# A ninth home for expert weight tiles, and an expert's scatter as three bf16 parts

## The chip, the core and the metric

One core of a Trainium2 chip runs the whole program. The metric is the device time of one execution in microseconds; the time before is the median of three runs. Engines are named as in the profile: PE is TensorE's matmuls, PEld its weight loads, DVE is VectorE, ACT is ScalarE, POOL is GpSimd and SP is SyncE, whose queue issues almost all transfers.

## The reference

One inference step of a one-layer encoder trunk on 256 prompt frames and 64 decode frames, 320 tokens of width 1024: a mixer (gated delta rule heads and latent attention heads), attention over 256 memory tokens, and a mixture of experts. The change lies in the last, which computes for the normalised rows `h`:

```
logits = h @ w_router + b_router
top_val, top_idx = top_k(logits, 4)          # 4 of 32 experts for each token
gate = softmax(top_val)
# for each expert e, on the rows that chose it:
gu  = xb @ w_gu[e] + b_gu[e]                 # 1024 -> 2048
gt  = min(gu[:, :1024], 7);  up = clip(gu[:, 1024:], -7, 7)
act = gt * sigmoid(1.702 * gt) * (up + 1)
y   = act @ w_down[e] + b_down[e]            # 1024 -> 1024
# y times its gate is added to the token's row
```

All inputs and outputs are float32. The weights of the 32 experts are 32 x 12 MiB, and each is read once.

## The kernel before, in words

The first part of the program (mixer, memory attention, router) runs up to about 400 us and is a long hand-ordered chain over all engines. The second part runs the 32 experts one after another.

**Weight tiles.** An expert has `TILES` = 6 tiles of 128 x 4096 float32 (2 MiB): four of `w_gu`, two of `w_down`. The 192 tiles are numbered in order of use, and tile `n` goes to home `n % SLOTN` of `SLOTN` = 8 homes in the on-chip memory (`slot_sb`, L265: six in the tile `weights`, one in `stream`, one in `small_weights`). SyncE issues all loads. The first eight tiles are loaded at points of the first part where their homes have come free (`first_tiles`, L511, called from L518 to L530). After them `refill` (L532) loads tile `n` once `n - 7` tiles have been used up (the semaphore `tile_used`, which TensorE raises as it finishes a tile). The refills stand in a loop over `TURN` = 4 experts, 7 passes, and the last 16 are written out (L544). TensorE's experts stand in a loop of the same `TURN` (L1783), those that are left over are written out.

**One expert** on TensorE (`expert`, L1777): `gate_up` (L1696) multiplies the 64 gathered rows by the four `w_gu` tiles, waiting for each tile to land. Between its tiles stand the three blocks of `scatter` (L1753) of the expert before. Then `gather` (L1671) fetches the rows of the next expert with bf16 products, during which ACT and DVE compute the activation (`activations`, L2358). Then `down` (L1733) transposes the activation and multiplies it by the two `w_down` tiles into the PSUM bank `PS[3]`.

**The scatter.** ACT copies `PS[3]` to `y_sb` in float32 (`copies`, L1026) and raises `y_ev`. TensorE multiplies a one-hot matrix `slotT` by `y_sb`, one block of 128 tokens at a time. The contraction has 64 rows, and the two halves of the 1024 columns sit on two halves of the partitions, so the two products of a block work on different rows of the array and write different banks:

```
for half in range(2):
    part = slice(64 * half, 64 * half + 64)
    mm(PS[bank + half][:, :], slotT[part, b * P:(b + 1) * P], y_sb[part, :])
```

A float32 product appears as two instructions in the trace. DVE then adds each result, times the token's gate, to the rows in `x3` (`accumulate`, L2368, its instruction at L2377). After the last expert the three blocks are scattered, added and stored with nothing left beside them.

Helpers record many operations under one line: L1049 is every matmul, L1052 every transpose, L610 every ACT operation, L1813 and L1817 DVE's two-tensor and scalar operations, L418 a load by `load`, L536 and L544 a refill.

Of the kernel before, what the change touches and what calls it, by code (L numbers as in the profile page):

```python
# [15 lines left out]
BF16 = mybir.dt.bfloat16  # L16
I32 = mybir.dt.int32
ALU = mybir.AluOpType
# [3 lines left out]
P = 128  # L22
# [4 lines left out]
TB = (T + P - 1) // P  # L27
# [13 lines left out]
E, TOPK, FF = 32, 4, 1024  # L41
# [47 lines left out]
def trunk_kernel(nc, x_prompt, x_sample, cache_kv_latent, cache_k_rope, state_gdn, state_conv, cache_mem_k,  # L89
# [5 lines left out]
    with ctx:  # L95
        def sb(name, cols, dt=F32, parts=P):
            return ctx.enter_context(nc.sbuf_tensor(name, [parts, cols], dt))
# [3 lines left out]
        def sem(name):  # L101

            if name not in sems:
                sems[name] = ctx.enter_context(nc.semaphore(name))
            return sems[name]
# [25 lines left out]
        W = sb("weights", 24576)  # L131
        VK = sb("stream", 12288)
        V, KV = VK[:, 0:8192], VK[:, 8192:12288]
        KT = KV[:, 2816:4096]
        RH = sb("small_weights", 6912)
        R, HM = RH[:, 0:4352], RH[:, 4352:6912]
        X = sb("x", TB * D)
        XS = sb("scaled", TB * D)
        CO = sb("const", C_N)
# [3 lines left out]
        PS = [ctx.enter_context(nc.psum_tensor(f"bank{i}", [P, 512], F32)) for i in range(8)]  # L143
# [117 lines left out]
        b3 = R[0:96, 0:1024].bitcast(BF16)  # L261


        GT, TILES, SLOTN, TURN = 4, 6, 8, 4
        slot_sb = [W[:, 4 * FF * n:4 * FF * (n + 1)] for n in range(6)] + [VK[:, 5888:9984], RH[:, 2816:6912]]  # L265

        def tile_at(n):

# [10 lines left out]

        def extra(j):  # L280

            return [(slot_sb[t], f"ld_slot{t}", j * 16 + 16 * (TILES * E // SLOTN + 1)) for t in range(TILES)]

        xparts = V[:, 0:4608].bitcast(BF16).rearrange("p (b s d) -> p b s d", b=TB, s=3)
        bdn = V[0:96, 4608:5632]
        bd3 = R[0:96, 1960:2472].bitcast(BF16)
        wr_sb = V[:, 5632:5888].rearrange("p (k n) -> p k n", k=KD)
        slotT = R[:, 1024:1024 + TB * P]
        xgT = R[:, 1408:1920].rearrange("p (k t) -> p k t", k=KD)
        gt_sb, sig_sb, up_sb = XS[:, 0:512], XS[:, 512:1024], XS[:, 1024:1536]  # L290
        act_sb = XS[:, 1536:2048]
        actT = XS[:, 2048:2560].rearrange("p (k t) -> p k t", k=4)
        y_sb = XS[:, 2560:3072]
        sel = R[0:96, 1920:1952].bitcast(BF16)
        gcur = R[:, 1952:1955]
        gate = KT[:, 0:96].rearrange("p (b e) -> p b e", b=TB)
# [119 lines left out]
        def _(sp):  # L416
            def load(dst, src, name):
                sp.dma_start(dst, src).then_inc(sem(name), 16)  # L418

            def k_major(w, k0, k1):  # L420

                return w[k0 * P:k1 * P, :].rearrange("(k p) n -> p k n", p=P)

            def b_major(a):
                return a.rearrange("(b p) n -> p b n", p=P)

            load(x3[:, 0:2, :], b_major(x_prompt[0]), "ld_x")
            load(x3[0:DEC, 2, :], x_sample[0], "ld_x")
            load(CO[:, :], consts, "ld_const")
# [24 lines left out]
            load(wmk_sb, k_major(w_mk[0], 0, KD), "ld_wmk")  # L454
            sp.wait_ge(sem("pj_ev"), ring_at("z", NZ - 1) + 1)
            load(wmv_sb, k_major(w_mv[0], 0, KD), "ld_wmv")

            sp.wait_ge(*at("lat_ready"))
            sp.dma_start(b_major(p_lat[0, 0]), cl[:, 0:2, 384:640]).then_inc(sem("st_lat"), 16)
# [40 lines left out]
            for n in range(3):  # L500
                load(braw[32 * n:32 * n + 32, :], b_gu[0], "ld_bias")

            def tile_rows(e, t, first):

                if t < GT:
                    w, k = w_gu[0, e, 2 * t * P:(2 * t + 2) * P, :], 2
                else:
                    w, k = w_down[0, e, 4 * (t - GT) * P:(4 * (t - GT) + 4) * P, :], 4
                return w.rearrange("(p k) n -> p (k n)" if first else "a (p k) n -> p (a k n)", k=k)

            def first_tiles(t0, t1):  # L511
                for t in range(t0, t1):
                    load(slot_sb[t], tile_rows(t // TILES, t % TILES, True), f"ld_slot{t}")

            sp.wait_ge(sem("st_conv"), 32)
            sp.wait_ge(sem("st_mk"), 32)
            first_tiles(2, GT)
# [9 lines left out]
            first_tiles(1, 2)  # L527
            first_tiles(TILES, TILES + 1)
            sp.wait_ge(sem("lg_mm"), TB)
            first_tiles(TILES + 1, SLOTN)  # L530

            def refill(n, i):  # L532

# [19 lines left out]
            for n in range(2 * TB):  # L553
                b, c = n // 2, 512 * (n % 2)
# [4 lines left out]
            with sp.If(n_extra > 0):  # L559
                with sp.Fori(0, n_extra) as j:  # L560
                    e = sp.value_load(xlist[0:1, bass.ds(j, 1)], min_val=0, max_val=E - 1)
# [46 lines left out]
        def _(act):  # L608
            def run(out, in_, func=ACT.Copy, **kw):
                return act.activation(out, in_, func, **kw)  # L610
# [257 lines left out]
            for step, *at_ in CHAIN[:-len(INSIDE)]:  # L868
                i = at_[0]
# [156 lines left out]
            def copies(it):  # L1026
                for i in range(2):
                    act.wait_ge(sem("actT_tr"), it * 2 + i + 1)
                    run(actT[:, 2 * i:2 * i + 2, :], PS[2 - 2 * i][:, 0:256].rearrange("p (k t) -> p k t", k=2))\
                        .then_inc(sem("actT_ev"), 1)  # L1030
                act.wait_ge(sem("tile_used"), it * TILES + TILES)
                run(y_sb, PS[3][:, :]).then_inc(sem("y_ev"), 1)

            sigmoid(0)
            copies(0)
# [11 lines left out]
        def _(pe):  # L1047
            def mm(out, lhsT, rhs, start=True, stop=True):
                return pe.matmul(out, lhsT, rhs, start=start, stop=stop)  # L1049
# [703 lines left out]
            def scatter(it, b, bank=6, free=None):  # L1753

                if b == 0:
                    pe.wait_ge(sem("y_ev"), it + 1)
                    pe.wait_ge(sem("slotT_ready"), it + 1)
                pe.wait_ge(sem("acc_done"), it * (2 * TB) + (2 * (b if free is None else free) + 1))
                for half in range(2):
                    part = slice(64 * half, 64 * half + 64)  # L1760
                    mm(PS[bank + half][:, :], slotT[part, b * P:(b + 1) * P], y_sb[part, :])\
                        .then_inc(sem("scat_mm"), 1)

            pe.wait_ge(sem("x3_part"), 2 * TB)
            gather(0, ((0, 1), (2,)))
# [37 lines left out]
        def _(dve):  # L1803
# [8 lines left out]
            def tt(out, a, b, op):  # L1812
                return dve.tensor_tensor(out, a, b, op)  # L1813
# [533 lines left out]
            def rows_in(g):  # L2347

                dve.wait_ge(sem("gather_mm"), g + 1)
                tt(xgT, PS[4][:, :].rearrange("p (k t) -> p k t", k=KD), bcast(c_ffn2, [P, KD, SLOTS], 2), ALU.mult)\  # L2350
                    .then_inc(sem("xg_ready"), 1)
# [6 lines left out]
            def activations(it):  # L2358
                dve.wait_ge(sem("gate_mm"), it + 1)
                ts(gt_sb, PS[0][:, :], LIMIT, None, ALU.min).then_inc(sem("gt_ready"), 1)  # L2360
                dve.wait_ge(sem("tile_used"), it * TILES + GT)
                ts(up_sb, PS[1][:, :], LIMIT, -LIMIT, ALU.min, ALU.max)
                dve.wait_ge(sem("sig_ready"), it + 1)
                tt(sig_sb, gt_sb, sig_sb, ALU.mult).then_inc(sem("act_ready"), 1)
                dve.wait_ge(sem("act_ready"), it * 2 + 1)
                dve.scalar_tensor_tensor(act_sb, up_sb, 1.0, sig_sb, ALU.add, ALU.mult).then_inc(sem("act_ready"), 1)

            def accumulate(it, e, second=6):  # L2368
                dve.tensor_copy(gcur, gate[:, :, bass.ds(e, 1)].rearrange("p b a -> p (b a)")).then_inc(sem("gcur_ready"), 1)
                dve.wait_ge(sem("gcur_ready"), it + 1)  # L2370
                for n in range(2 * TB):
                    b, half = n // 2, n % 2
                    rows = P if b < 2 else DEC
                    dve.wait_ge(sem("scat_mm"), it * (2 * TB) + (n + 1))
                    xx = x3[0:rows, b, 512 * half:512 * half + 512]
                    bank = (second if b == 1 else 6) + half
                    dve.scalar_tensor_tensor(xx, PS[bank][0:rows, :], gcur[0:rows, b:b + 1], xx, ALU.mult, ALU.add)\  # L2377
                        .then_inc(sem("acc_done"), 1)
# [22 lines left out]
            dve.wait_ge(sem("x3_add"), 2 * TB)  # L2401
            dve.memset(KT[:, 1209:1210], 0.0).then_inc(sem("acc_done"), 1)
            with dve.Fori(1, E) as it:
                accumulate(it - 1, it - 1)
                dve.wait_ge(sem("acc_done"), it * (2 * TB) + 1)
                rows_back(it)
                slots(it + 1, None)
                activations(it)
                select(it + 1)
                rows_in(it + 1)  # L2410
            accumulate(E - 1, E - 1, second=0)
            dve.wait_ge(sem("acc_done"), E * (2 * TB) + 1)
            n_extra = dve.value_load(xlist[0:1, 2 * LIST:2 * LIST + 1], min_val=0, max_val=LIST - 1)
            with dve.If(n_extra > 0):
                dve.wait_ge(sem("st_out"), 16 * (2 * TB))
                with dve.Fori(0, n_extra) as j:
                    e = dve.value_load(xlist[0:1, bass.ds(j, 1)], min_val=0, max_val=E - 1)
                    part = dve.value_load(xlist[0:1, bass.ds(j + LIST, 1)], min_val=1, max_val=XTRA)
                    dve.wait_ge(sem("slots_tr"), j + (E + 1))
                    slots(e, part * SLOTS)  # L2420
                    dve.wait_ge(sem("bias_mm"), j + E)
                    select(e)
                    rows_in(j + (E + 1))
                    rows_back(j + (E + 1))
                    activations(j + E)
                    accumulate(j + E, e)
                    dve.wait_ge(sem("acc_done"), j * (2 * TB) + ((E + 1) * (2 * TB) + 1))
            dve.memset(KT[:, 1210:1211], 0.0).then_inc(mark("y_final"), 1)
# [29 lines left out]
```

## Time and profile before

| what | value |
|---|---|
| runs | 1334.8, 1336.63, 1337.2 us; median 1336.63 |
| span of the profiled execution | 1334.2 us |
| PE busy | 1283.6 us (96%) |
| DVE busy, ACT busy | 459.1 us (34%), 215.0 us (16%) |
| HBM read | 436.62 MB, 330 GB/s over the span |
| chain that ended last | PE 72%, DMA 19%, SP queue 3%, DVE 3%, ACT 2% |

The time of the profiled execution itself is not listed apart from its span; the span is 0.6 us below the fastest of the three runs and 2.4 us below their median. The span runs from the first instruction to the last. A busy PE includes the modelled ends of its pipelined matmuls, so 96% does not say that PE sets the end in every stage; that is read from the chain, stage by stage.

### The profile page before, as it was taken

To read this page: it belongs to the slowest core of one execution; us is meant where nothing else is said; L and a number is where in the kernel's file an instruction comes from. 1 tells how busy PE (TensorE), PEld (TensorE's weight loads), DVE (VectorE), ACT (ScalarE), POOL (GpSimd) and SP (SyncE) were. 2 spreads that over 40 slices of the span, in tenths; PEclk is the share of its full clock that TensorE was granted. 3 is DMA by queue.
4 is the path that set the end of the run, shared out by engine and by line. 5 is a ranking of instruction groups with operands and counts; after the bars stand their busy time and mean duration, and the time that the engine had idled before them with its cause. 6 is when DMAs were issued, how large, how long until landed. Compare 5 with 4: busy or idle time off the path is not lost.

```text
span 1334.2 us, 20970 instructions
## 1 busy us (share of the span) xinstructions
PE 1283.6 (96%) x8616; PEld 585.2 (44%) x8616; DVE 459.1 (34%) x977; ACT 215.0 (16%) x573; POOL 19.5 (1%) x28
## 2 busy tenths in 40 slices
PE   5999999999999999999999999999999999999997
PEld 4577655567655333343333433333433333333332
DVE  2364234432655233332233322333322332332223
ACT  3451343640341000000000000000000000000000
POOL 0000001100000000000000000000000000000000
PEclk9999999989998999999999999999999999999999
DMA  9511010843218999999999999999999999999996
GB/s 338 210 64 62 5 29 16 288 178 134 79 70 349 429 428 426 428 428 429 428 429 427 429 427 429 428 429 428 428 429 428 429 428 429 429 429 428 427 428 251
DMA packets 48051, 440.60 MB, mean 330 GB/s; under 512 B 7635, under 2 KB 10169, under 8 KB 23334
## 3 DMA queue, kind: packets, MB, share of 16 engines
q1 hardware_dynamic: 47916, 439.90, 79.2%
q8 instruction: 33, 0.54, 0.2%
q14 instruction: 12, 0.10, 0.0%
q10 hardware_dynamic: 90, 0.06, 0.0%
HBM read 436.62 MB, written 3.33 MB: 330 GB/s over the span
## 4 chain that ended last, share of the span: by engine, by line
PE 72%; DMA 19%; SPq 3%; DVE 3%; ACT 2%; issue 1%; POOL 0%; DVEq 0%
PE bank L1049 70%; DMA weights<-in_w_gu 16%; DMA small_weights<-in_w_gu 3%; SPq L418 3%; PE bank L1052 2%; DMA gain_cols<-in_norm_ffn 1%; ACT scaled L610 1%; POOL stats L582 0%; ACT stream L610 0%; PE bank L1687 0%; DVE weights L1813 0%; DVE x L2377 0%; DVE x L2226 0%; DVE stats L2156 0%; DVE x L1813 0%
## 5 line engine op out<-in xcount | busy, mean ns | idle before, releaser
L1049 PE MATMUL bank<-weights,small_weights 128*64 128x512 f32 (+3 forms) x1632 | 376.3, 589 | 6.6 <-DMA weights<-in_w_gu 6.6
L2377 DVE SCALAR_TENSOR_TENSOR x<-bank,small_weights,x 128x512 f32<-128x512 f32 (+1 forms) x192 | 134.8, 743 | 603.8 <-PE bank L1049 603.8
L1049 PEld LDWEIGHTS bank<-weights,small_weights 128*64 128x64 f32 (+1 forms) x1632 | 117.4, 138 | 224.3 <-issue 188.8
L1049 PE MATMUL bank<-weights,scaled 128*64 128x512 f32 x768 | 170.3, 595 | 6.1 <-ACT scaled L610 6.1
L610 ACT ACTIVATE scaled<-bank 128x256 f32<-128x256 f32 (+5 forms) x153 | 58.2, 408 | 327.0 <-PE bank L1049 242.5
L610 ACT ACTIVATE scaled<-scaled 128x512 f32<-128x512 f32 x32 | 20.2, 630 | 554.5 <-DVE scaled L1817 554.5
L1049 PE MATMUL bank<-scaled,small_weights 64*128 64x512 f32 x384 | 108.1, 640 | 1.4 <-DVE x L2377 0.7
L1049 PE MATMUL bank<-small_weights 128*64 128x512 f32 (+2 forms) x488 | 105.6, 514 | 1.0 <-DMA small_weights<-in_w_gu 0.5
L1049 PEld LDWEIGHTS bank<-weights,scaled 128*64 128x64 f32 x768 | 53.8, 137 | 106.0 <-issue 98.9
L1049 PE MATMUL bank<-small_weights,weights 128*128 128x320 f32 (+3 forms) x320 | 86.7, 421 | 0.7 <-ACT small_weights L610 0.7
L1049 PEld LDWEIGHTS bank<-stream 128*128 128x128 bf16 (+1 forms) x2416 | 75.0, 100 | 27.5 <-issue 26.4
L1049 PE MATMUL bank<-stream 128*128 128x64 bf16 (+1 forms) x2416 | 79.2, 196 | 1.1 <-ACT stream L610 1.1
L1049 PE MATMUL bank<-stream,small_weights 128*64 128x512 f32 (+4 forms) x328 | 71.3, 535 | 2.6 <-DMA stream<-in_w_gu 1.3
L1049 PEld LDWEIGHTS bank<-small_weights 128*64 128x64 f32 (+2 forms) x488 | 34.2, 129 | 84.8 <-issue 80.1
L1049 PEld LDWEIGHTS bank<-small_weights,weights 128*128 128x128 f32 (+2 forms) x320 | 57.6, 192 | 25.2 <-issue 4.4
L1049 PE MATMUL bank<-weights 64*64 64x64 f32 (+5 forms) x752 | 66.5, 267 | 0.0
L1049 PEld LDWEIGHTS bank<-scaled,small_weights 64*128 64x128 f32 x384 | 29.0, 184 | 79.0 <-issue 75.9
L1049 PE MATMUL bank<-small_weights,stream 128*128 128x320 f32 (+4 forms) x212 | 56.5, 424 | 0.0
L1049 PEld LDWEIGHTS bank<-weights 64*64 64x64 f32 (+3 forms) x752 | 39.2, 145 | 22.8 <-issue 21.3
L1049 PEld LDWEIGHTS bank<-small_weights,stream 128*128 128x128 f32 (+1 forms) x212 | 37.1, 194 | 16.6 <-issue 3.1
L1049 PEld LDWEIGHTS bank<-stream,small_weights 128*64 128x64 f32 (+1 forms) x328 | 26.0, 148 | 41.2 <-issue 33.5
L1052 PE MATMUL bank<-const,scaled 128*128 128x128 f32 (+1 forms) x176 | 32.0, 311 | 5.1 <-DVE scaled L1817 2.9
(191 smaller groups left out, 847.2 us busy)
## 6 DMA issues: line engine op xcount, KB each, us to landing
weights<-in_w_gu SPq DMA_DIRECT2D x96, 2048.0 KB, 27.5
weights<-in_w_down SPq DMA_DIRECT2D x48, 2048.0 KB, 27.8
stream<-in_w_gu SPq DMA_DIRECT2D x16, 2048.0 KB, 26.7
small_weights<-in_w_gu SPq DMA_DIRECT2D x16, 2048.0 KB, 27.5
stream<-in_w_down SPq DMA_DIRECT2D x8, 2048.0 KB, 30.0
small_weights<-in_w_down SPq DMA_DIRECT2D x8, 2048.0 KB, 30.3
weights<-in_w_in SPq DMA_DIRECT2D x4, 2048.0 KB, 14.3
stream<-in_w_out SPq DMA_DIRECT2D x2, 2048.0 KB, 10.6
```

What stands on the lines that cost most here:

```text
L418: sp.dma_start(dst, src).then_inc(sem(name), 16)
L610: return act.activation(out, in_, func, **kw)
L1049: return pe.matmul(out, lhsT, rhs, start=start, stop=stop)
L1052: return pe.transpose(out, in_, ident[0:in_.shape[0], 0:in_.shape[0]])
L2377: dve.scalar_tensor_tensor(xx, PS[bank][0:rows, :], gcur[0:rows, b:b + 1], xx, ALU.mult, ALU.add)\
```

## The change

`SLOTN` becomes 9 with a new tile of 128 x 4096 float32 as the ninth home, and `TURN` becomes 3 (9 homes and 18 tiles a pass). The ninth tile is loaded in the first part, right behind `w_mv` on SyncE's queue. Refill `n` now waits for `n - 8` used tiles. The expert's output goes out of `PS[3]` as three bf16 parts: the rounded value, the rounded rest, and what is left, made by ACT, DVE, ACT and DVE in turn; the scatter multiplies each by a bf16 `slotT` and adds them up in PSUM. To find room, the activation is written over `gt_sb`, the rest over `up_sb`, and the reserve `dynamic_dma_scratch_size` is set to 1024 bytes of a partition.

```diff
+        W2 = sb("more_weights", 4 * FF)
...
-        GT, TILES, SLOTN, TURN = 4, 6, 8, 4
-        slot_sb = [W[:, 4 * FF * n:4 * FF * (n + 1)] for n in range(6)] + [VK[:, 5888:9984], RH[:, 2816:6912]]
+        GT, TILES, SLOTN, TURN = 4, 6, 9, 3
+        slot_sb = [W[:, 4 * FF * n:4 * FF * (n + 1)] for n in range(6)] + [VK[:, 5888:9984], RH[:, 2816:6912], W2[:, :]]
...
-        slotT = R[:, 1024:1024 + TB * P]
+        slotT = R[:, 1024:1024 + TB * P // 2].bitcast(BF16)
...
-        act_sb = XS[:, 1536:2048]
-        actT = XS[:, 2048:2560].rearrange("p (k t) -> p k t", k=4)
-        y_sb = XS[:, 2560:3072]
+        act_sb = gt_sb
+        actT = XS[:, 1536:2048].rearrange("p (k t) -> p k t", k=4)
+        y_rest = up_sb
+        y_part = [XS[:, 2048 + 256 * i:2304 + 256 * i].bitcast(BF16) for i in range(3)]
...
             load(wmv_sb, k_major(w_mv[0], 0, KD), "ld_wmv")
 
+            first_tiles(SLOTN - 1, SLOTN)
+
             sp.wait_ge(*at("lat_ready"))
...
-            first_tiles(TILES + 1, SLOTN)
+            first_tiles(TILES + 1, SLOTN - 1)
...
                 act.wait_ge(sem("tile_used"), it * TILES + TILES)
-                run(y_sb, PS[3][:, :]).then_inc(sem("y_ev"), 1)
+                run(y_part[0], PS[3][:, :]).then_inc(sem("y_high"), 1)
+                act.wait_ge(sem("y_rest"), it + 1)
+                run(y_part[1], y_rest).then_inc(sem("y_middle"), 1)
...
                 if b == 0:
-                    pe.wait_ge(sem("y_ev"), it + 1)
+                    pe.wait_ge(sem("y_low"), it + 1)
                     pe.wait_ge(sem("slotT_ready"), it + 1)
                 pe.wait_ge(sem("acc_done"), it * (2 * TB) + (2 * (b if free is None else free) + 1))
-                for half in range(2):
-                    part = slice(64 * half, 64 * half + 64)
-                    mm(PS[bank + half][:, :], slotT[part, b * P:(b + 1) * P], y_sb[part, :])\
-                        .then_inc(sem("scat_mm"), 1)
+                for i in range(3):
+                    for half in range(2):
+                        part = slice(64 * half, 64 * half + 64)
+                        m = mm(PS[bank + half][:, :], slotT[part, b * P:(b + 1) * P], y_part[i][part, :], i == 0, i == 2)
+                        if i == 2:
+                            m.then_inc(sem("scat_mm"), 1)
...
+            def output_parts(it):
+
+                dve.wait_ge(sem("y_high"), it + 1)
+                tt(y_rest, PS[3][:, :], y_part[0], ALU.subtract).then_inc(sem("y_rest"), 1)
+                dve.wait_ge(sem("y_middle"), it + 1)
+                tt(y_part[2], y_rest, y_part[1], ALU.subtract).then_inc(sem("y_low"), 1)
...
             with dve.Fori(1, E) as it:
+                output_parts(it - 1)
                 accumulate(it - 1, it - 1)
...
+            output_parts(E - 1)
             accumulate(E - 1, E - 1, second=0)
...
-    nc = bacc.Bacc("TRN2", target_bir_lowering=False, num_devices=1)
+    nc = bacc.Bacc("TRN2", target_bir_lowering=False, num_devices=1, dynamic_dma_scratch_size=1024)
```

## Rows read from the trace of the kernel before

**Rows 1.** Profile page, busy tenths in 40 equal slices of the span.

```profile
PE   5999999999999999999999999999999999999997
...
DMA  9511010843218999999999999999999999999996
```

**Rows 2.** Busy time by stretch: engine busy (instructions), granted clock, DMA share, GB/s.

```profile
430.00:993.00 563.00, 558.22 (x3856) 210.91 (x3852) 173.45 (x299) 37.05 (x78) 0.00 (x0) 1.00 1.01 428
...
1009.00:1300.00 291.00, 280.48 (x1914) 104.12 (x1912) 85.49 (x148) 18.86 (x40) 0.00 (x0) 1.00 1.01 428
```

**Rows 3.** Chain of waits, merged: start us, length us, what ended last.

```profile
428.82 27.28 PE bank L1049 x186
...
965.25 27.28 PE bank L1049 x186
...
1055.58 33.29 DMA weights<-in_w_gu
...
1143.60 33.36 DMA weights<-in_w_gu
```

**Rows 4.** Timeline of SyncE's queue: start us, length, transfer issued.

```profile
126.22 0.37 SPq L418 DMA_DIRECT2D weights<-in_w_mv  x1
...
186.49 0.39 SPq L459 DMA_DIRECT2D out<-stream  x1
...
414.10 4.02 SPq L536 DMA_DIRECT2D weights<-in_w_gu  x2
```

**Rows 5.** Busy time by stretch, around the early load and the first refill.

```profile
130.00:135.00 5.00, 5.00 (x88) 3.64 (x82) 3.11 (x4) 0.00 (x0) 0.00 (x0) 1.00 0.76 292
...
140.00:160.00 20.00, 19.46 (x196) 13.65 (x192) 6.70 (x19) 6.21 (x22) 0.51 (x1) 1.00 0.01 2
...
410.00:412.00 2.00, 2.00 (x14) 0.72 (x12) 1.97 (x4) 0.00 (x0) 0.00 (x0) 1.00 0.03 12
```

**Rows 6.** Timeline of all engines, the end of the last expert.

```profile
1317.19 3.65 PE L1049 MATMUL bank<-stream,scaled 128*64 128x512 f32 x16 [0.23 <-ACT scaled L610]
...
1320.67 3.60 PE L1049 MATMUL bank<-small_weights,scaled 128*64 128x512 f32 x16
...
1324.32 0.60 ACT L610 ACTIVATE scaled<-bank 128x512 f32<-128x512 f32 x1 [6.91 <-PE bank L1049]
...
1324.97 1.99 PE L1049 MATMUL bank<-scaled,small_weights 64*128 64x512 f32 x8 [0.70 <-ACT scaled L610]
...
1326.20 4.03 DVE L2377 SCALAR_TENSOR_TENSOR x<-bank,small_weights,x 128x512 f32<-128x512 f32 x6 [9.14 <-PE bank L1049]
...
1327.67 1.13 PE L1049 MATMUL bank<-scaled,small_weights 64*128 64x512 f32 x4 [0.71 <-DVE x L2377]
```

**Rows 7.** Instruction groups by form, 430 to 1325 us: busy, mean ns of one.

```profile
L1818 DVE TENSOR_SCALAR scaled<-bank 128x512 f32<-128x512 f32 x31 | 21.4, 692 | 16.8 <-PE bank L1049 16.8
...
L610 ACT ACTIVATE scaled<-scaled 128x512 f32<-128x512 f32 x31 | 19.5, 630 | 536.4 <-DVE scaled L1817 536.4
...
L1049 PEld LDWEIGHTS bank<-scaled,small_weights 64*128 64x128 f32 x374 | 28.2, 184 | 77.0 <-issue 75.5 <-ACT scaled L610 1.6
```

**Rows 8.** Timeline of TensorE around the scatter of an expert.

```profile
1294.35 0.63 PE L1049 MATMUL bank<-small_weights 96*64 96x512 bf16 x4
...
1299.29 1.13 PE L1049 MATMUL bank<-scaled,small_weights 64*128 64x512 f32 x4
...
1300.34 0.41 PE L1049 MATMUL bank<-small_weights 96*64 96x512 bf16 x2
```

**Rows 9.** Timeline and stretches: a bf16 gather at half and full clock.

```profile
405.03 4.00 PE L1049 MATMUL bank<-stream 128*128 128x64 bf16 x72 [1.05 <-ACT stream L610]
...
425.13 2.27 PE L1049 MATMUL bank<-stream 128*128 128x64 bf16 x72
...
404.00:408.00 4.00, 2.97 (x57) 3.00 (x58) 3.65 (x15) 2.17 (x5) 0.00 (x0) 0.50 1.00 426
...
1330.00:1331.00 1.00, 0.00 (x0) 0.00 (x0) 0.23 (x1) 0.00 (x0) 0.00 (x0) 0.87 0.88 283
```

More of the change, by code:

```diff
@@ L280, in extra @@
         def extra(j):
-            return [(slot_sb[t], f"ld_slot{t}", j * 16 + 16 * (TILES * E // SLOTN + 1)) for t in range(TILES)]
+            return [(slot_sb[t], f"ld_slot{t}", j * 16 + 16 * ((TILES * E - t + SLOTN - 1) // SLOTN + 1)) for t in range(TILES)]
         xparts = V[:, 0:4608].bitcast(BF16).rearrange("p (b s d) -> p b s d", b=TB, s=3)
@@ L425, in b_major, with tile_rows, first_tiles @@
                 return a.rearrange("(b p) n -> p b n", p=P)
+            def tile_rows(e, t, first):
+                if t < GT:
+                    w, k = w_gu[0, e, 2 * t * P:(2 * t + 2) * P, :], 2
+                else:
+                    w, k = w_down[0, e, 4 * (t - GT) * P:(4 * (t - GT) + 4) * P, :], 4
+                return w.rearrange("(p k) n -> p (k n)" if first else "a (p k) n -> p (a k n)", k=k)
+            def first_tiles(t0, t1):
+                for t in range(t0, t1):
+                    load(slot_sb[t], tile_rows(t // TILES, t % TILES, True), f"ld_slot{t}")
             load(x3[:, 0:2, :], b_major(x_prompt[0]), "ld_x")
@@ L501, in _ @@
                 load(braw[32 * n:32 * n + 32, :], b_gu[0], "ld_bias")
[L503 to L513, printed above, removed]
             sp.wait_ge(sem("st_conv"), 32)
@@ L2425, in _ @@
                     activations(j + E)
+                    output_parts(j + E)
                     accumulate(j + E, e)
```

## The prediction

> **What bounds the kernel now.** I read the page's 40 slices first [rows 1]: TensorE is at nine tenths nearly throughout, so its line alone says nothing, but from the 14th slice (about 434 us) the transfers are full as well and stay so. Both could set the pace of the experts, and the table of stretches [rows 2] parts them: TensorE is busy 558.2 of 563 us up to 993 us, but only 280.5 of 291 us after 1009 us, while the transfers hold 428 GB/s in both. The chain of waits [rows 3] says which one ends last. It names TensorE in one line per expert from 428.82 to 965.25 us, 20 lines in 19 steps of 28.23 us. From about 1009 us it names transfers, and equal places three experts apart (1055.58, 1143.60) are 88.02 us apart: 18 tiles, **4.89 us a tile, 29.34 us an expert**. So the transfers are the slower side throughout; TensorE lived off its lead of eight tiles until the lead was used up. The end is the stream's, and then a tail that only the last expert's work fills.
>
> How much is TensorE out of the way? At its own step the `down` of the last expert would start at 428.82 + 31 x 28.23 = 1303.95 us; it starts at 1317.19 [rows 6]. TensorE has 13.2 us in hand.
>
> **The change, part by part.** *The ninth home.* Tile 8 now comes with the first refill, issued at 414.10 us [rows 4]. Until then the transfers idle (share 0.03 at 410 to 412 us) [rows 5], and afterwards they are full to the tail. Moved behind `w_mv`, tile 8 is issued at about 126.6 us. What it is moved past on SyncE's queue: everything from the latent stores to tile 7, and all transfers of the first part after `w_mv`. Its issue costs the queue about 0.37 us, as its neighbour, and the next entry there goes out at 186.49 us, held by a wait that a late 0.37 us doesn't reach [rows 4]. Its bytes queue behind `w_mv`, in a stretch where the share falls from 0.76 to 0.01 for 20 us [rows 5]. That idle time is the cover; without it the cost would be one tile, 4.9 us, in the first part. So: nothing. The first refill, now tile 9, still waits for the first used tile, at the same 414.10 us; the stream from there has 183 tiles instead of 184. Every tile of it lands one place earlier, **-4.89 us** [rows 3]. TensorE's 13.2 us take that whole.
>
> The Trainium skill ("DMA: Bandwidth & Descriptors", "Where 436 GB/s comes from") says that for transfers from HBM the memory's share of about 358 GB/s for a core binds, below the fabric's 435. A tile of 2.10 MB would then take an estimated 5.86 us and the gain would be a microsecond larger. The trace disagrees: 428 GB/s [rows 2], so the sum keeps 4.89.
>
> *The parts of the output.* Now `PS[3]` is done at 1320.67 + 3.60 = 1324.27 us, ACT copies from 1324.32 to 1324.92, the scatter starts at 1324.97 [rows 6]: 0.70 us, with two hand-overs of 0.05. The new chain is an ACT copy out of PSUM (0.60), a DVE subtraction out of PSUM (0.69, the nearest row of 512 columns), an ACT copy in the on-chip memory (0.63) and a second subtraction (0.69) [rows 7], with five hand-overs: 2.61 + 0.25 = 2.86 us, **+2.16 us**. Neither subtraction with a bf16 operand is in the trace at this size. If both were as cheap as 0.56 and the hand-overs 0.04 I would have 2.5 us, if each step took 0.1 more, 3.3; I take the rows' value, which are of the same columns and engines.
>
> In the 31 earlier experts this chain has cover: the scatter's first block comes only after two bias products and the first tile's sixteen, some 4.9 us after `down` ends (from 1294.35, the bias, to 1299.29, with 0.71 us of waiting for the tile in it) [rows 8], so about 1.3 us remain. ACT, waiting for the first rest, has only the next sigmoid behind it; DVE, waiting twice, has `accumulate` and `rows_back` behind it, which wait for the scatter or are needed after it. If the cover were gone, each microsecond beyond it would be paid from TensorE's 1.1 us an expert first.
>
> *The scatter.* A block is four float32 instructions in 1.13 us, 1.05 from start to next start [rows 8]; the pace of such instructions is 3.48 / 16 us, so two go side by side in 0.43 [rows 6]. It becomes six bf16 instructions. Four bf16 ones of 512 columns take 0.63 us and two 0.41 [rows 8], so a pair adds 0.22: three pairs, 0.66 against 0.87, **-0.2 us** a block. In the loop that is 0.6 us an expert off TensorE, which the stream hides. In the tail DVE starts adding 1.23 us after the scatter starts and then adds without a gap for 4.03 us [rows 6], so only the first block's 0.2 counts. That these pairs overlap on row halves is not in the trace for bf16; if all six went singly, each behind its own load of 0.184 us [rows 7], a block would take 6 x (0.22 + 0.18) = 2.4 us. I take the overlap, since the float32 ones show it in the same shape.
>
> *The rest.* `accumulate`'s gate copy now stands behind the subtractions, beside the scatter: nothing. The shorter loop body has ten turns where there were seven; the steps of [rows 3] already contain turns and differ little, and TensorE isn't the bound: nothing. The two aliases and the smaller reserve add no instruction.
>
> **Sum**: -4.89 + 2.16 - 0.2 = -2.9 us, a span of 1334.2 - 2.9 = 1331.3 us. The span stands 2.4 us under the median of the runs; carried to the median, 1336.63 - 2.9 = **1333.7 us**.
>
> **The rivals.** *The clock falls in the tail.* TensorE will be idle for 2.9 us ahead of the last scatter, where it idled for 0.70. In the trace, with no product after 1327.67 + 1.13 = 1328.80, the granted clock is down to 0.87 at 1330 to 1331 us, and 0.50, the lower level of 1.2 GHz, stands at 404 to 408; there a gather of 72 products took 4.00 us against 2.27 at 2.4 GHz, 1.76 times [rows 9]. Three pairs would take 1.16 us rather than 0.66: 0.5 later for the first block. The last block may start 1.47 us after DVE's first addition and needs 1.16 + 0.37; DVE gets to it after 4 x 0.67 = 2.7, so 0.3 more. Against it: this idle stretch is short, and full work stands ahead of it. Time 1333.7 + 0.8 = **1334.5 us**, 18%. The Trainium skill ("TensorE: Matmul & The Clock Gate", "HAM oscillation") warns of just this, bursts of products parted by waits that run at the lower clock; the half-clock gather agrees that it happens in this kernel.
>
> *The stream gains nothing*, because some release of a home, not the transfers, paces it, and only the longer tail stays: 1336.63 + 2.16 - 0.2 = **1338.6 us**. The share of 1.01 all along [rows 2] speaks against it. 8%.
>
> *TensorE becomes the bound (slower).* The place is the scatter's block in the loop. The point from which it decides: 28.23 + 3 (x - 1.05) = 29.34, so x = 1.42 us. At the single-file price of 2.4 an expert would take 32.3 us, the last `down` would start at 428.82 + 31 x 32.3 = 1430 us, 113 later, and with the tail the time would be about **1453 us**. The overlapping float32 rows speak against it. 4%.
>
> **How the numbers follow.** The forecast has 70%. The runs spread over 2.4 us, so a median may stand 1.2 off either way. The cheap end of the parts' chain gives 1333.3 and less 1.2 about 1332; the clock's case plus 1.2 gives 1335.7. The range of 1332.0 to 1335.8 leaves out the last two rivals. About 0.2%, 2.7 us, is what a measurement of this kernel can tell from no change, and the forecast is just beyond it: two in three of its cases count as faster (0.46), with a third of the clock's (0.06) 0.52. Slower is the last rival and a little of the third case, 0.05. The rest, 0.43, is the same.
>
> **What would show it.** Right: transfers full from the same 414 us, the last `down` starting about 4.9 us earlier (1312.3), ACT, DVE, ACT, DVE in turn for some 2.9 us before the last scatter, blocks near 0.9 us, and the chain turning from TensorE to transfers at another expert. Wrong: a `down` at 1317, a tail chain beyond 3.3 us, blocks over 1.4 us, or `w_mv` landing late enough to hold the first part.

## The result and the profile after

The changed kernel takes 1331.4 us (median of 6 runs, 1327.0 to 1332.8) beside 1336.3 us for the kernel before in the same rounds: ratio 0.9966, 95% interval 0.9953 to 0.9978, so **4.9 us faster** where 2.9 were forecast, and 0.6 us below the range. The profiled execution took 1326.99 us, the shortest of the six, with a span of 1325.2 us.

The spans, 1334.2 and 1325.2, must not be subtracted: the two executions differ already before the experts. This is the chain of waits of the kernel after, merged (start us, length us, what ended last), as [rows 3] for the one before:

```profile
405.55 17.59 PE bank L1055 x160
424.56 26.36 PE bank L1055 x192
...
724.83 26.36 PE bank L1055 x192
...
1259.41 40.30 DMA weights<-in_w_gu
...
1306.55 7.11 PE bank L1055 x32
...
1317.38 4.04 DVE x L2392 x6
```

The first line is the first expert's first product. In the kernel before it stands at

```profile
409.81 17.59 PE bank L1049 x160
```

so 4.3 us of the spans' difference arose in the first part, which the change doesn't touch but for one load. A second profile of the changed kernel (e8, below) has this line at 410.01 us, so it is a scatter of executions. TensorE's granted clock differs there too (busy time by stretch, before and after; third number from the end, 0.86 and 0.97):

```profile
250.00:300.00 50.00, 48.75 (x225) 30.95 (x224) 19.72 (x75) 26.83 (x83) 2.01 (x2) 0.86 0.66 232
```

```profile
250.00:300.00 50.00, 48.75 (x242) 31.19 (x241) 19.71 (x75) 27.59 (x87) 2.01 (x2) 0.97 0.73 256
```

That the clock makes the difference is not shown. From here on I measure from the first expert's first product. **The stretch** from it to the start of the last `down` is 1317.19 - 409.81 = 907.38 us before [rows 6] and 1306.55 - 405.55 = 901.00 after: 6.38 us shorter, not 4.89. **The tail**, from there to DVE's first addition of the last scatter, is 9.01 us before and 10.83 after, 1.82 longer. Together -4.6 us.

The chain turns from TensorE to transfers behind 12 lines, not 20; an expert alone takes TensorE (724.83 - 424.56) / 11 = 27.30 us, not 28.23. At 1009 to 1300 us the transfers are as full as before [rows 2]:

```profile
1009.00:1300.00 291.00, 273.79 (x1980) 101.49 (x1978) 97.46 (x167) 24.96 (x50) 0.00 (x0) 1.00 1.01 429
```

The tail of the kernel after (timeline of all engines), as [rows 6]:

```profile
1313.68 0.60 ACT L614 ACTIVATE scaled<-bank 128x512 bf16<-128x512 f32 x1 [6.91 <-PE bank L1055]
1314.31 0.69 DVE L1821 TENSOR_TENSOR scaled<-bank,scaled 128x512 f32<-128x512 f32 x1 [7.97 <-ACT scaled L614]
1315.04 0.63 ACT L614 ACTIVATE scaled<-scaled 128x512 bf16<-128x512 f32 x1 [0.76 <-DVE scaled L1821]
1315.70 0.69 DVE L1821 TENSOR_TENSOR scaled<-scaled 128x512 bf16<-128x512 f32 x1 [0.69 <-ACT scaled L614]
...
1316.45 1.47 PE L1055 MATMUL bank<-scaled,small_weights 64*128 64x512 bf16 x12 [2.81 <-DVE scaled L1821]
1317.38 4.03 DVE L2392 SCALAR_TENSOR_TENSOR x<-bank,small_weights,x 128x512 f32<-128x512 f32 x6 [0.91 <-PE bank L1055]
```

ACT, DVE, ACT, DVE in turn, 2.81 us from the end of `down` at 1313.64 where it was 0.70: +2.11. DVE then starts 0.93 us after the scatter, 0.30 sooner than before.

What the stretch gained beyond a tile shows where tiles land. TensorE waits for most tiles at the end, so the starts of its blocks of sixteen products (x16, one tile) are landings. In the kernel before (timeline of TensorE):

```profile
1250.42 3.65 PE L1049 MATMUL bank<-weights,small_weights 128*64 128x512 f32 x16 [0.19 <-DMA weights<-in_w_gu]
...
1265.10 3.65 PE L1049 MATMUL bank<-weights,small_weights 128*64 128x512 f32 x16 [0.37 <-DMA weights<-in_w_gu]
...
1270.70 3.65 PE L1049 MATMUL bank<-weights,small_weights 128*64 128x512 f32 x16 [0.55 <-DMA weights<-in_w_gu]
...
1280.49 3.65 PE L1049 MATMUL bank<-small_weights 128*64 128x512 f32 x16 [0.17 <-DMA small_weights<-in_w_gu]
...
1295.70 3.65 PE L1049 MATMUL bank<-weights,small_weights 128*64 128x512 f32 x16 [0.71 <-DMA weights<-in_w_gu]
```

Three tiles at the pace of 4.89 take 14.68 us, as from 1250.42 to 1265.10. But the one tile to 1270.70 takes 5.60, and the three to 1295.70 take 15.21: two slips, 0.71 and 0.53 us. The kernel after has none: from 1255.71 its landings are 9.79, 4.90, 14.67, 4.90, 4.89 and 4.90 us apart (two, one, three, one, one and one tile); the three are

```profile
1270.40 3.65 PE L1055 MATMUL bank<-weights,small_weights 128*64 128x512 f32 x16 [0.48 <-DMA weights<-in_w_gu]
...
1285.07 3.65 PE L1055 MATMUL bank<-stream,small_weights 128*64 128x512 f32 x16 [0.36 <-DMA stream<-in_w_gu]
```

The table of transfer queues for 1200 to 1300 us has, in the kernel before only, a line of another kind:

```profile
q8 instruction: 3, 0.05, 0.2%
```

These are loads of program code, about 16 KB each (0.05 MB for 3), which the table counts on the same 16 transfer engines as the weights. The queue `q8` is TensorE's: in e5 below only TensorE's program is rearranged, and its loads go from 11 to 64. One load at 1263 to 1266 us and one at 1287 to 1289 us go with the two slips; the third, at 1248 to 1251 us, left none. From 415 to 1320 us there are 11 before and 7 after. `TURN` = 4 leaves three experts written out behind the loop, `TURN` = 3 leaves one.

### The profile page after: what moved, and what is told of

Same layout as the page of the kernel before. It is cut to its first block, busy times and chain, and to the rows that moved or that the text cites. A ratio compares the mean times of both kernels' runs of the same rounds, so it can differ in the third digit from the quotient of the medians.

```text
span 1325.2 us, 21556 instructions
## 1 busy us (share of the span) xinstructions
PE 1254.1 (95%) x8808; PEld 571.9 (43%) x8808; DVE 498.7 (38%) x1041; ACT 234.8 (18%) x605; POOL 19.4 (1%) x28
## 4 chain that ended last, share of the span: by engine, by line
PE 54%; DMA 37%; DVE 3%; SPq 3%; ACT 1%; issue 1%; POOL 0%; DVEq 0%
PE bank L1055 52%; DMA weights<-in_w_gu 36%; SPq L420 3%; PE bank L1058 2%; DMA gain_cols<-in_norm_ffn 1%; ACT scaled L614 1%; POOL stats L586 0%; DVE weights L1821 0%; DVE x L2392 0%; DVE x L2234 0%; ACT stream L614 0%; DVE stats L2164 0%; DVE stream L1821 0%; PE bank L1693 0%; DVE x L1821 0%
## 5 line engine op out<-in xcount | busy, mean ns | idle before, releaser
L1055 PE MATMUL bank<-weights,small_weights 128*64 128x512 f32 (+4 forms) x1456 | 336.7, 589 | 16.9 <-DMA weights<-in_w_gu 15.5
L1055 PE MATMUL bank<-weights,scaled 128*64 128x512 f32 x704 | 155.9, 595 | 5.1 <-ACT scaled L614 5.1
L614 ACT ACTIVATE scaled<-scaled 128x512 f32<-128x512 f32 x64 | 40.3, 630 | 519.8 <-DVE scaled L1825 495.6
L1821 DVE TENSOR_TENSOR scaled<-bank,scaled 128x512 f32<-128x512 f32 x32 | 22.1, 691 | 254.8 <-ACT scaled L614 254.8
L1055 PE MATMUL bank<-stream,small_weights 128*64 128x512 f32 (+4 forms) x408 | 89.7, 548 | 6.4 <-DMA stream<-in_w_gu 5.1
L1055 PE MATMUL bank<-small_weights 96*64 96x512 bf16 (+2 forms) x408 | 87.8, 498 | 1.7 <-DVE small_weights L1821 0.8
L1055 PE MATMUL bank<-scaled,small_weights 64*128 64x512 bf16 x576 | 78.7, 379 | 3.7 <-DVE scaled L1821 2.8
L1055 PEld LDWEIGHTS bank<-scaled,small_weights 64*128 64x128 bf16 x576 | 20.3, 94 | 92.2 <-issue 75.5
L1055 PEld LDWEIGHTS bank<-small_weights 96*64 96x64 bf16 (+2 forms) x408 | 28.8, 128 | 61.8 <-issue 57.5
L1821 DVE TENSOR_TENSOR scaled<-scaled 128x512 f32<-128x512 f32 x64 | 43.9, 687 | 22.2 <-ACT scaled L614 22.2
```

## The experiments

The theory: of the stretch's 6.4 us, 4.9 are the ninth home and some 1.4 the code that is no longer loaded late; the three parts only cost. The rival: the shorter scatter gave the 1.4. Each kernel ran in five rounds beside the kernel before. Stretch and tail are those defined above, from the chain and the timeline of one profile of each. Where kernels should agree the stretch repeats within 0.3 us: 901.00 and 901.12 (changed), 907.38 and 907.41 (before, e1), 901.16, 901.11 and 901.39 (e2, e7, e6). But for the kernel before, e5 and e6, the last load of each count comes behind the last `w_gu` tile, too late to move the stretch; of those that count the changed kernel has 6, the kernel before 11.

| kernel | time against before, 95% interval | stretch, us | tail, us | code loads, 415 to 1320 us |
|---|---|---|---|---|
| before | | 907.38 | 9.01 | 11 |
| changed | 0.9966 (0.9953 to 0.9978) | 901.00 | 10.83 | 7 |
| the same again, e8 | 0.9964 (0.9950 to 0.9977) | 901.12 | 11.46 | 7 |
| parts only, e1 | 1.0017 (1.0007 to 1.0027) | 907.41 | 11.29 | 12 |
| ninth home, loop of three, e2 | 0.9947 (0.9929 to 0.9964) | 901.16 | 9.01 | 7 |
| changed, ten written out, e3 | 0.9988 (0.9976 to 1.0000) | 904.29 | 11.47 | 21 |
| changed, loop of six, e4 | 1.0029 (1.0017 to 1.0042) | 910.26 | 10.82 | 56 |
| before, written out ahead, e5 | 1.0144 (1.0125 to 1.0163) | 927.65 | 9.01 | 64 |
| e2, written out ahead, e6 | 0.9948 (0.9934 to 0.9961) | 901.39 | 9.02 | 7 |
| e2, ninth tile at 400 us, e7 | 0.9958 (0.9944 to 0.9971) | 901.11 | 9.76 | 7 |
| e2, four written out, e9 | 0.9971 (0.9959 to 0.9983) | 902.40 | 9.01 | 12 |
| e2, ninth tile in the stream, e10 | 0.9997 (0.9987 to 1.0007) | 905.75 | 9.02 | 7 |

**e1: the parts without the home.**

```diff
-        GT, TILES, SLOTN, TURN = 4, 6, 9, 3
+        GT, TILES, SLOTN, TURN = 4, 6, 8, 4
...
-            first_tiles(SLOTN - 1, SLOTN)
...
-            first_tiles(TILES + 1, SLOTN - 1)
+            first_tiles(TILES + 1, SLOTN)
```

> Eight homes and a loop of four experts as before, with the scatter in three bf16 parts. My theory: the changed kernel gained 4.9 us where 2.9 were forecast, because the stream of weight tiles shortened by 6.4 us and not by 4.9; the rest comes from code that no longer has to be loaded (only one expert is written out behind the loop instead of three), not from the scatter. Then the parts alone only lengthen the tail: 2.1 us more ahead of the last scatter, 0.3 less in it, so 1.8 us slower than before, about 1338.1 us, with the last tile landing as late as before. Rival: the shorter scatter lets TensorE release homes sooner and so shortens the stream by some 1.5 us; then this kernel is within 0.5 us of the one before.

0.17% slower, about 2.3 us (0.9 to 3.6). The chain:

```profile
410.20 17.59 PE bank L1052 x160
...
1317.61 7.11 PE bank L1052 x32
...
1327.52 1.32 PE bank L1052 x6
1328.90 4.10 DVE x L2389 x6
```

The stretch is 907.41 us, as before to 0.03. The parts take 0.9 us an expert off TensorE and nothing off the end: the rival is out, and the tail's price is seen alone.

**e2: the home without the parts**, with `y_sb`, `y_ev` and the float32 scatter of the kernel before put back into the changed one.

> Nine homes and a loop of three experts, with the scatter in float32 and the output copied once, as before. My theory: one tile fewer in the stream, 4.9 us, and 1.2 to 1.5 us for the two written-out experts whose code is no longer loaded beside the stream, and no longer tail: 6.1 to 6.4 us faster than before, about 1330 us, and faster than the changed kernel by some 1.6 us. Rival (the scatter gave the extra 1.5 us): 4.9 us faster, the same as the changed kernel. In the trace my theory wants no instruction transfer between 1200 and 1300 us, and tiles landing at an even 4.89 us to the end.

7.1 us faster than before (4.8 to 9.5):

```profile
407.52 17.59 PE bank L1052 x160
...
1308.68 7.11 PE bank L1052 x32
...
1317.69 4.05 DVE x L2380 x6
```

The stretch is that of the changed kernel, the tail that of the one before. One late code load is left, where none was expected, at 1286 to 1288 us, and it leaves no slip (TensorE's timeline):

```profile
1287.19 3.65 PE L1052 MATMUL bank<-stream,small_weights 128*64 128x512 f32 x16 [0.37 <-DMA stream<-in_w_gu]
...
1296.99 3.65 PE L1052 MATMUL bank<-more_weights,small_weights 128*64 128x512 f32 x16 [0.19 <-DMA more_weights<-in_w_gu]
```

The two tiles to 1296.99 take 9.80 us, twice the pace, and the three to 1287.19 take 14.69.

**e3: more code behind the loop**, the same work.

```diff
-            with sp.Fori(0, (E - 2) // TURN) as i:
+            with sp.Fori(0, PASSES) as i:
...
-            for e in range(1 + (E - 2) // TURN * TURN, E):
+            for e in range(1 + PASSES * TURN, E):
```

with `PASSES` = 7 in all four places.

> The changed kernel with 7 passes of its loop of three experts instead of 10, so that ten experts are written out behind the loop instead of one; the work is the same. My theory: the code of written-out experts is loaded by the same transfer engines that carry the weights, and a load holds back one of them by some 0.6 us. Three written-out experts cost the kernel before about 1.2 us in two slips of tile landings, so nine more cost about 3.7 us: about 1.2 us faster than before instead of 4.9, with slips of 0.5 to 0.7 us among the tile landings from about 1020 us on. Rival (code is loaded without cost to the stream): as the changed kernel, 4.9 us faster than before.

1.6 us faster than before (0 to 3.2) where the theory said 1.2 and the rival 4.9; the stretch grew by 3.3 us, with 14 code loads more. A slip among the landings, on TensorE's timeline:

```profile
1069.40 3.65 PE L1055 MATMUL bank<-stream,small_weights 128*64 128x512 f32 x16 [0.49 <-DMA stream<-in_w_gu]
...
1085.14 3.65 PE L1055 MATMUL bank<-weights,small_weights 128*64 128x512 f32 x16 [1.42 <-DMA weights<-in_w_gu]
```

Three tiles in 15.74 us, 1.06 over the pace, where 1.42 us of TensorE's waiting is for the tile. 3.3 us for 14 loads is 0.24 each on average; nine experts with 14 loads make 1.6 loads an expert. SyncE's refills are written out further here too; e4 has no more of them written out than the changed kernel, and its stream is delayed as well.

**e4: a loop of six** (`TURN` = 6 in the changed kernel).

> The changed kernel with a loop of six experts and 5 passes, one expert written out behind it: three experts' code more to load, but in the first pass of the loop, where TensorE still lives off its lead of tiles. If a load beside the stream costs the same wherever it falls, since the stream is the bound from its start, this kernel loses about 1.2 us of the 4.9 and is 3.7 us faster than before. If only loads in the late part count, because the early ones fall on other transfer engines than the one that lags, it is as fast as the changed kernel, 4.9 us faster than before.

Both expectations missed: 3.9 us slower than before, 8 to 9 slower than the changed kernel. The queues' table for 415 to 1320 us and TensorE's timeline at the end of a pass say what happens:

```profile
q8 instruction: 56, 0.92, 0.4%
```

```profile
588.37 7.09 PE L1055 MATMUL bank<-weights,scaled 128*64 128x512 f32 x32 [0.23 <-ACT scaled L614]
597.40 0.62 PE L1055 MATMUL bank<-small_weights 96*64 96x512 bf16 x4 [1.94 <-issue]
```

56 loads, spread over all passes and not the first alone: a body of six experts is loaded anew at each pass, with 11 loads from 588 to 754 us, and TensorE stands for 1.94 us with nothing but its own instructions to wait for ("issue"). The stretch is 9.3 us longer for 49 loads, 0.19 each on average. The transfers stay the bound: from 796.83 us on the chain names them, and its lines show that the delay does not come evenly:

```profile
882.57 40.16 DMA weights<-in_w_gu
...
926.63 41.67 DMA weights<-in_w_gu
...
972.17 40.17 DMA weights<-in_w_gu
...
1060.26 41.73 DMA weights<-in_w_gu
```

Such a line and the next are nine tiles apart, 44.06 us at the pace (882.57 to 926.63) but 45.54 where a step falls (926.63 to 972.17). From 834.69 to 1265.03 us there are 26 loads and three steps of some 1.5 us, about half of the 9.3; the other half came earlier.

**e5: the kernel before with its three written-out experts ahead of the loop.**

```diff
+            for e in range(1, 4):
+                expert(e, fixed(e))
             with pe.Fori(0, (E - 2) // TURN) as i:
                 for c in range(TURN):
-                    expert(i * TURN + (1 + c), turned(i, c))
-            for e in range(1 + (E - 2) // TURN * TURN, E):
-                expert(e, fixed(e))
+                    expert(i * TURN + (4 + c), turned(i, c))
```

(`turned` counts its tiles from expert 4 accordingly.)

> The kernel before, eight homes and float32 scatter, with its three written-out experts ahead of TensorE's loop instead of behind it: the same code to load, but none of it late. If a code load beside the stream costs wherever it falls, the time from the first expert's first product to the last down product stays at 907.4 us and the time is that of the kernel before. If only loads behind the loop cost, that stretch is 906.1 us and the time 1.2 us shorter. In both theories no instruction transfer shows between 600 and 1300 us and the tiles land at an even 4.89 us to the end.

Missed by far: 1.44% slower, 19 us, with the same instructions. The chain at the end of one pass, then TensorE's timeline inside it:

```profile
623.79 7.09 PE bank L1049 x32
...
658.64 27.28 PE bank L1049 x186
```

```profile
633.06 0.62 PE L1049 MATMUL bank<-small_weights 96*64 96x512 bf16 x4 [2.19 <-issue]
...
638.66 1.88 PE L1049 MATMUL bank<-weights,small_weights 128*64 128x512 f32 x3 [2.00 <-issue]
```

This expert takes 34.85 us instead of 28.2, with stalls on "issue" of 2.19 and 2.00 us, and there are 64 code loads: the loop of four, which was loaded once in the kernel before, is loaded at each pass when it stands elsewhere. TensorE became the bound: the chain names it for every expert, to the last `down` at 1334.86 us. So e5 does not tell early loads from late ones.

The Trainium skill ("Runtime: NRT & Kernel Launch", "Instruction fetch mechanics") says that TensorE has room for 128 KiB of code, refilled in 16 KiB blocks through a DMA queue of its own sequencer. By that, at 1.6 blocks an expert (e3), an estimated 9 blocks of a loop of six don't fit and 5 of a loop of three do; e4 and the changed kernel agree. The same section of the Trainium skill says that a taken branch to a target outside the current window of two blocks waits for a fetch. By that the loop of three would be loaded at each pass as well, and the measurement decides against it: the changed kernel has no load on `q8` from 520 to 1300 us. A loop of four, an estimated 6 to 7 blocks, fits in the kernel before and not in e5; why its place decides was not tried. The same section of the Trainium skill calls the cost of crossing a block boundary mostly hidden. Here a block costs the stream 0.24 us on average (e3), as the stream is the bound.

**e6: one written-out expert ahead of the loop of three**, in e2.

> Nine homes, loop of three, float32 scatter, and the one written-out expert ahead of the loop instead of behind it. One late instruction transfer fewer than in the kernel with the ninth home alone: by the code theory at most 0.4 us faster than that one, so 6 to 7 us faster than before; if the place of the loads is indifferent, the same as it. The stretch from the first expert's first product to the last down product, 901.2 us with the ninth home alone, should be 900.8 to 901.2.

As e2 (6.9 us faster than before, 5.2 to 8.8), with a stretch 0.2 us longer, no late load and two more early ones. So one late load more or less decides nothing that can be measured here, and neither do two early ones.

**e7: the ninth tile loaded at about 400 us**, in e2.

```diff
-            first_tiles(SLOTN - 1, SLOTN)
...
-            first_tiles(TILES + 1, SLOTN - 1)
+            first_tiles(TILES + 1, SLOTN)
```

> The kernel with the ninth home alone, but its first tile is loaded behind the eighth, at about 400 us, instead of at 126 us. The transfers idle from about 409.5 to 415 us in the kernel before, 5.3 us, and a tile takes 4.9. My theory: what makes a home worth a tile is that its first load falls in idle time, whichever; this gap is just wide enough, so the time is that of the kernel with the early load within 0.5 us, 6 to 7 us faster than before. Rival: the load pushes the first refill back and the home is worth nothing; then only the shorter code is left, 1.2 to 1.5 us faster than before.

5.6 us faster than before (3.9 to 7.5): the rival is out. Stretch and tail together are 0.7 us longer than with the early load, a little beyond the 0.5 expected, since here the last tile of all is waited for (TensorE's timeline):

```profile
1315.11 3.65 PE L1050 MATMUL bank<-weights,scaled 128*64 128x512 f32 x16 [0.54 <-DMA weights<-in_w_down]
```

**e8: the changed kernel again.**

> The changed kernel itself, beside the others on the same chip: 4.9 us faster than before by its earlier measurement. The kernels with the ninth home and the float32 scatter should be 1.5 to 2 us faster than it by every theory that puts the price of the three parts into the tail, and equal to it by one that lets the parts pay for themselves.

4.8 us faster than before (3.1 to 6.7); e2 and e6 gained 7.1 and 6.9. So the ninth home with the float32 scatter is faster than the kernel before, and by the traces faster than the changed one: the intervals against e8 overlap, but the stretches are equal within 0.3 us and the tails are 9.01 and 11.46 us. That tail is 0.6 longer than in the first profile. Timeline and busy time by stretch of e8 (third number from the end: TensorE's granted clock):

```profile
1321.03 2.74 PE L1055 MATMUL bank<-scaled,small_weights 64*128 64x512 bf16 x12 [2.81 <-DVE scaled L1821]
1322.59 4.03 DVE L2392 SCALAR_TENSOR_TENSOR x<-bank,small_weights,x 128x512 f32<-128x512 f32 x6 [1.54 <-PE bank L1055]
```

```profile
1320.00:1321.00 1.00, 0.00 (x0) 0.00 (x0) 0.72 (x2) 0.24 (x1) 0.00 (x0) 0.68 0.00 0
1321.00:1322.00 1.00, 0.97 (x6) 0.43 (x8) 0.05 (x1) 0.00 (x0) 0.00 (x0) 0.50 0.04 8
```

The clock is down to its lower level while TensorE stands idle for the parts, and DVE starts 1.56 us after the scatter, not 0.93.

**e9: four experts behind the loop of three**, in e2 (`PASSES` = 9, as in e3).

> The kernel with the ninth home and the float32 scatter, with 9 passes of its loop of three instead of 10: four experts are written out behind the loop instead of one, about as much late code as in the kernel before. By the code theory the stretch from the first expert's first product to the last down product grows by 1.0 to 1.5 us, from 901.2 to between 902.2 and 902.7, with slips among the tile landings behind 1200 us, and the time is some 1.2 us longer than with the ninth home alone, 5 to 6 us faster than before. If it was the ninth home itself that evened out the landings, the stretch stays at 901.2.

The stretch is 902.40 us, 1.24 longer, with five loads more, as the code theory said, and the time 3.9 us faster than before (2.3 to 5.5), where 5 to 6 were expected. The slip on TensorE's timeline:

```profile
1243.45 3.65 PE L1052 MATMUL bank<-stream,small_weights 128*64 128x512 f32 x16 [0.18 <-DMA stream<-in_w_gu]
...
1259.51 3.65 PE L1052 MATMUL bank<-weights,small_weights 128*64 128x512 f32 x16 [1.74 <-DMA weights<-in_w_gu]
```

Three tiles in 16.06 us, 1.38 too long.

**e10: the ninth home, but its tile in the stream.**

```diff
-            first_tiles(SLOTN - 1, SLOTN)
...
             first_tiles(TILES + 1, SLOTN - 1)
+            sp.wait_ge(sem("tile_used"), 1)
+            first_tiles(SLOTN - 1, SLOTN)
```

> Nine homes, loop of three, float32 scatter, but the ninth home's first tile waits for the first used tile and so stays in the stream, which has 184 tiles again; only the code is that of the loop of three. By my theory the stretch is a tile longer than with the early load, 901.2 + 4.9 = 906.1 us, and 1.3 us shorter than the 907.4 of the kernel before; the time is 1 to 1.5 us faster than before. If the shorter loop is worth nothing, 907.4 and no difference; if the early load is not what gives the tile back, 901.2 and 6 to 7 us faster.

```profile
410.68 17.59 PE bank L1052 x160
...
1316.43 7.11 PE bank L1052 x32
```

The stretch is 905.75 us: 4.6 longer than with the early load, 1.6 shorter than before. This parts the two terms, for the stretch. The time, 0.4 us faster (0.9 slower to 1.7 faster), misses the 1 to 1.5 expected and is too coarse to show the second term. Of the 1.6 us the two late slips of the kernel before are 1.24; the other 0.4 arose earlier, where that kernel has two more code loads (500 to 600 us), and could also come from the ninth home itself.

## Why the prediction was wrong, step by step

- *The bound* was right: the stream sets the end, and TensorE's time per expert doesn't; e1 is its cleanest proof. *The ninth home* was right: forecast -4.89, measured -4.6 (e2 against e10). Its cover held: with the early load the first expert's first product stands at 405.55 and 410.01 us, without it at 409.81 and 410.20 (before, e1). e7 shows that the gap ahead of the first refill would nearly have done too.
- *The loop* is **the step that failed**. "The shorter loop body has ten turns where there were seven [...] and TensorE isn't the bound: nothing." I looked for its price on TensorE and missed that a shorter body leaves fewer experts written out, one and not three, and that their code comes through the transfer engines, which are the bound. The term stood at 0 and measured -1.2 to -1.6 us of the stretch: 1.49 in the changed kernel beyond a tile, 1.24 in e9, 1.63 in e10. That fewer written-out experts are worth this is shown (e3, e9); that it is by their loads rests on the slips that stand beside loads and on e4; how a load delays the stream is not shown.
- *The three parts*: forecast +2.16 and -0.2, measured +2.11 and -0.30. The pairs do overlap: a block is 0.82 us (at 1318.84 us in the kernel after), and three save TensorE 0.9 us an expert.
- *The clock's fall in the tail* was given 18% and 0.8 us. It fell before the last scatter was through in four of the five traces with parts (e1, e3, e4, e8; not in the first profile) and cost 0.6 us or less.
- *The sum* by measured terms is -6.38 + 1.82 = -4.6 us, or -3.8 with e8's stretch and tail. The medians say 4.9 and 4.8, with intervals of some 1.7 us either way, so the terms close. The 1331.4 us lie 2.3 under the forecast of 1333.7: 0.3 is the median before, which came to 1336.3 and not 1336.63 with more runs, some 1.5 the loop's term, which stood at zero without bounds, and the rest is within the interval.
- The two rivals that went furthest (no gain in the stream, TensorE as the bound through the scatter) did not occur.

Left open: why one code load passes without a slip (e2) and others make a step of 0.5 to 1.5 us (before, e4). It would fit that a load holds back one of the 16 transfer engines and a tile waits for the slowest, but no view here shows the engines singly. Early loads cost too where there are many, as half of e4's delay came before 834.69 us.

## What to carry to other kernels

Where a stream of transfers is the bound, one more buffer was worth just the tile that it loads in idle time, and work taken off an engine that waits for the stream was worth nothing; the same work may cost in the tail, where nothing covers it. Count the code among the transfers: how far a loop is written out, and whether its body stays loaded, is traffic on the same engines, and the table of transfer queues shows it. Here the ninth home and the loop of three with the old scatter are the better kernel, 6.9 to 7.1 us faster than before in e6 and e2.

## What the runs showed of the hardware that I had not expected

- Loads of 16 KB of code delayed a saturated stream by 0.19 to 0.33 us each on average (e4 9.3 us for 49, e3 3.3 for 14, e10 1.63 for five fewer). By their bytes alone, at 428 GB/s, it would be an estimated 0.04 us. The delay comes unevenly: three steps of some 1.5 us among 26 loads in e4, none for the late one in e2.
- A loop of four experts was loaded once where it followed one written-out expert and at every pass where it followed four: 64 loads and 19 us.
- Ahead of the last scatter TensorE stood idle for 2.81 us in two executions of the changed kernel. In e8 the granted clock was at its lower level (0.50, 1.2 GHz) from 1321 to 1322 us, as that scatter began; in the first profile it stayed at 1.00 from 1313 to 1321 us.
